# Order of GpSimd's products and the place of the skip term in a hybrid decoder step

**Profile.** One profiled execution on the slowest core, in us unless ns is written; L12 is line 12 of the kernel. 1 busy time (PEld: TensorE's weight loads), 2 busy tenths in 40 slices (PEclk: granted clock), 3 DMA queues, 4 the chain that ended last, 5 costly groups with the idle time before them and its releaser, 6 DMA issues. The chain is left out here.

```text
span 1364.4 us, 29707 instructions; the slowest of 8 cores (1360.4 to 1364.4 us)
## 1 busy us (share of the span) xinstructions
PE 1106.2 (81%) x7767; PEld 640.2 (47%) x7767; DVE 902.9 (66%) x1735; ACT 848.8 (62%) x1866; POOL 445.5 (33%) x935
## 2 busy tenths in 40 slices
PE   0243777878888888878888758999999999999997
PEld 0222445555555565556556433444444444445543
DVE  0123568877787877878877741894598389638862
ACT  1033677766777676677767641885588388737741
POOL 6004233243343333433342510861163055103310
PEclk9985799899999889999999979999999999989999
DMA  8982111112121211111211982991400230030002
GB/s 146 161 143 85 48 40 36 52 65 69 36 68 48 71 64 37 67 64 55 71 55 57 167 164 67 180 156 36 151 1 2 93 93 1 17 131 21 14 27 93
DMA packets 55880, 100.62 MB, mean 74 GB/s; under 512 B 8257, under 2 KB 35833, under 8 KB 55604
## 3 DMA queue, kind: packets, MB, share of 16 engines
q1 hardware_dynamic: 34788, 67.58, 15.4%
q0 software_dynamic: 20832, 30.07, 15.1%
q10 hardware_dynamic: 96, 1.08, 0.3%
HBM read 104.09 MB, written 25.76 MB: 95 GB/s over the span
## 5 line engine op out<-in xcount | busy, mean ns | idle before, releaser
L2176 PE MATMUL ps<-hnA,WA 128*128 128x512 bf16 x1408 | 311.8, 382 | 8.0 <-DVE hnA L1941 5.6
L1934 DVE SCALAR_TENSOR_TENSOR A<-R,vecB,A 128x512 f32<-128x512 f32 x352 | 243.3, 746 | 36.2 <-ACT A L2080 29.0
L2176 PEld LDWEIGHTS ps<-hnA,WA 128*128 128x128 bf16 x1408 | 136.7, 98 | 172.3 <-issue 14.2
L738 PE MATMUL ps<-hnA,WA 128*128 128x256 bf16 x1280 | 174.8, 283 | 32.1 <-ACT zy L1199 19.5
L1383 DVE SCALAR_TENSOR_TENSOR Acc<-Rst,vecA,Acc 128x256 f32<-128x256 f32 x384 | 164.4, 493 | 25.8 <-ACT Acc L1100 19.4
L2063 POOL COPY halo<-R 128x2 f32<-128x2 f32 x176 | 82.4, 468 | 286.3 <-ACT R L2079 280.9
L1989 PE MATMUL ps<-w_dn_sb,actT 128*128 128x512 bf16 x704 | 155.3, 379 | 1.6 <-DVE actT L1925 1.6
L738 PEld LDWEIGHTS ps<-hnA,WA 128*128 128x128 bf16 x1280 | 124.6, 101 | 65.6 <-issue 42.4
L1616 POOL COPY Rst<-halo 128x3 f32<-128x3 f32 x128 | 31.3, 246 | 340.8 <-DVE Acc L1383 325.3
L2079 ACT ACTIVATE R<-ps 128x512 f32<-128x512 f32 x176 | 105.2, 598 | 55.2 <-PE ps L2176 42.4
L2080 ACT ACTIVATE A<-ps,vecB 128x512 f32<-128x512 f32 x176 | 136.1, 774 | 0.0
(11 more groups left out here) (260 smaller groups left out, 2020.9 us busy)
## 6 DMA issues: line engine op xcount, KB each, us to landing
WA<-w_up POOLq DMA_DIRECT2D x10, 1024.0 KB, 19.4
xin<-x_p SPq DMA_DIRECT2D x16, 512.0 KB, 3.9
xres<-x_p SPq DMA_DIRECT2D x16, 512.0 KB, 4.7
x2s<-xres SPq DMA_DIRECT2D x16, 512.0 KB, 2.7
WA<-x2s SPq DMA_DIRECT2D x16, 512.0 KB, 4.7
y_p<-WA SPq DMA_DIRECT2D x16, 512.0 KB, 2.7
Hs<-st_ssm SPq DMA_DIRECT2D x48, 128.0 KB, 2.1
ssm_s<-Hs SPq DMA_DIRECT2D x48, 128.0 KB, 1.7
```

The source lines that it names most:

```text
L738: m = e.matmul(ps[:, bank, 0:T1], w_x_sb[:, kc, col:col + 128], hnT[t % 2][:, kc, :], start=kc == 0, stop=kc == 7)
L1934: e.scalar_tensor_tensor(At(half, fc), Rt(half, fc)[:, k:k + T2], fw(k, cc), At(half, fc), ALU.mult, ALU.add).then_inc(*up_dve.did(t, fc, ...
L2176: m = e.matmul(ps[:, 2 * half + fc % 2, :].rearrange("p (a b) -> p a b", a=2), w_up_of(kc, cc), hnA[:, :, kc, :], start=kc == 0, stop=kc == 7)
```

**Starting point.**

- time, median of 3 runs (lowest to highest): 1367.4 us (1365.51 to 1368.38)
- profiled execution: time, span of the slowest core: 1365.9 us, 1364.4 us
- spans of the 8 cores: 1360.4 to 1364.4 us
- TensorE busy, share of the span: 1106.2 us, 81%
- VectorE: 902.9 us, 66%
- ScalarE: 848.8 us, 62%
- GpSimd: 445.5 us, 33%
- mean granted TensorE clock of the slowest core: 0.953

**Reference program.**

```python
hn = rmsnorm(x, norm1_w)
z, xbc, dt_raw, v = split(hn @ w_in)              # 1536, 2048, 24, 512 columns
xbc = silu(causal_dwconv(xbc, conv_w, conv_b))    # width 4
xs, bm, cm = split(xbc)                           # 24 heads x 64, 4 groups x 64, 4 groups x 64
dt = softplus(dt_raw + dt_bias); a = -exp(a_log)
# chunks of 128 positions: acum = cumsum(dt * a) inside a chunk
y_diag = (C B^T * decay * dt, causal) @ xs        # inside the chunk
y_off  = exp(acum) * (C @ h_in)                   # from the state before the chunk
h      = exp(acum_end) * h_in + B^T @ (decay_to_end * dt * xs)
y = y_diag + y_off + d_skip[head] * xs            # the skip term D x
y = grouped_rmsnorm(y * silu(z))
x = x + concat(y, pool_mixer(v)) @ w_out          # means over 2, 4, 8, 16 positions
u = causal_dwconv(rmsnorm(x, norm2_w) @ w_up)     # width 3, 2 x 2816 columns
x = x + (silu(gate) * val) @ w_down
y_prompt = rmsnorm(x, final_norm_w)
```

**Change tried.** Three things are changed. In `yadd_mm` the product of the identity with xD is replaced by eight products per third, one for each head: a constant diagonal matrix with that head's D, 128 x 128 in bf16, times the head's 64 columns of x_tok. The 24 diagonal matrices are made once, at the start of the mixing stage, by 24 VectorE instructions in place of one copy; the xD multiplication and its buffer go, and the waits that stood before it stand on TensorE. On GpSimd `weigh_x` and `state_terms` 1 stand directly behind `decay_state` in all slots, ahead of every copy, and `state_terms` 2 follows the third load instead of the fifth. The scratch for the descriptors of dynamic DMAs is set to 8192 bytes per partition; without the argument the program took its default size.

```diff
--- before.py
+++ after.py
@@ -60,7 +60,7 @@
 
 
 def build_pass(table):
-    nc = bass.Bass("TRN2", target_bir_lowering=False)
+    nc = bass.Bass("TRN2", target_bir_lowering=False, dynamic_dma_scratch_size=8192)
 
     def dram(name, shape, kind, dt=F32):
         return nc.dram_tensor(name, list(shape), dt, kind=kind).ap()
@@ -636,8 +636,7 @@
     CBsb = sb(pst, "CBsb", [128, 4, 128], BF16)
     EM = [sb(pst, f"EM{i}", [128, 4, 128], BF16) for i in range(4)]
     y1b = sb(pst, "y1b", [128, 2, 512], BF16)
-    xD = sb(pst, "xD", [128, 2, 512], BF16)
-    D16 = sb(pst, "D16", [128, H], BF16)
+    diagD = sb(pst, "diagD", [128, H, 128], BF16)
     ss = [sb(pst, f"ss{i}", [128, 5]) for i in range(2)]
     prime = sb(pst, "prime", [128, 1])
     H32 = sb(pst, "H32", [128, 768])
@@ -796,12 +795,18 @@
         def yadd_mm(e, c, b):
             if not is_chunk(c):
                 return
-            wait(e, ssd_dve, c, "xD", b)
+            t, j = c // 2, c % 2
+            if c == 0 and b == 0:
+                e.wait_ge(*init_dve.total())
+            if j == 0:
+                wait(e, chan_act, t, "tok", b)
             wait(e, ssd_dve, c, "y1b", b)
             n = 3 * c + b
-            e.matmul(ps[:, y_bank(c, b), :], identb[:], xD[:, n % 2, :], start=True, stop=False, skip_group_check=True)
-            e.matmul(ps[:, y_bank(c, b), :], identb[:], y1b[:, n % 2, :], start=False, stop=False,
+            e.matmul(ps[:, y_bank(c, b), :], identb[:], y1b[:, n % 2, :], start=True, stop=False,
                      skip_group_check=True).then_inc(*ssd_mm.did(c, "yadd", b))
+            for h in range(8 * b, 8 * b + 8):
+                e.matmul(ps[:, y_bank(c, b), h % 8 * 64:(h % 8 + 1) * 64], diagD[:, h, :],
+                         x_tok[t % 2][:, j, h * 64:(h + 1) * 64], start=False, stop=False, skip_group_check=True)
 
         def ydiag_mm(e, c, k):
             if not is_chunk(c):
@@ -1338,12 +1343,6 @@
             n = 3 * c + b
             wait(e, ssd_mm, (n - 2) // 3, "yadd", (n - 2) % 3)
             wait(e, y_dve, c - 1, "sq", 3)
-            wait(e, chan_act, t, "tok", b)
-            if n == 0:
-                e.wait_ge(*init_dve.total())
-            e.tensor_tensor(xD[:, n % 2, :].rearrange("p (h d) -> p h d", d=P),
-                            x_tok[t % 2][:, j, b * 512:(b + 1) * 512].rearrange("p (h d) -> p h d", d=P),
-                            heads(D16[:, 8 * b:8 * b + 8], 8), ALU.mult).then_inc(*ssd_dve.did(c, "xD", b))
             wait(e, ssd_mm, c, "yoff", b)
             wait(e, ssd_act, t, "sm")
             e.tensor_tensor(y1b[:, n % 2, :].rearrange("p (h d) -> p h d", d=P),
@@ -1554,7 +1553,9 @@
 
         @block.vector
         def _(e):
-            e.tensor_copy(D16[:], D_bc[:]).then_inc(*init_dve.did())
+            for h in range(H):
+                m = e.tensor_scalar(diagD[:, h, :], ident[:], D_bc[:, h:h + 1], None, ALU.mult)
+            m.then_inc(*init_dve.did())
             for c in SLOTS:
                 chunk_scales(e, c)
                 y_off(e, c, 0)
@@ -1700,22 +1701,18 @@
                 n0 = 16 * t + 8 * j if t is not None else 0
                 ng = 8 if t is not None else 0
                 decay_state(e, c)
-                if j:
-                    weigh_x(e, c)
+                weigh_x(e, c)
+                state_terms(e, c, 1)
                 for i in range(10):
                     if i < ng:
                         history_save(e, n0 + i)
                         history_load(e, n0 + i + 4)
-                    if i == 0 and j == 0:
-                        weigh_x(e, c)
                     if i == 0 and c == NCH - 2:
                         load_up(e, 2)
                     elif i == 0 and c == NCH - 1:
                         wait(e, proj_mm, "z", NCH - 2, 2)
                         load_up(e, 5)
-                    if i == 1:
-                        state_terms(e, c, 1)
-                    elif i == 4:
+                    if i == 2:
                         state_terms(e, c, 2)
                     for n in ((0, 3, 4), (1, 2, 5), (6, 7), (8, 9), (), (), (), (), (), ())[i]:
                         window_sum(e, c, n)
```

**Forecast.** The prediction took waits between engines in the mixing stage, with GpSimd's order late, as the bound. Odd slots 22.2, even 21.0, slots 13 to 15 3.2, start minus 0.5: 45.9 us, so 1321.5 us median; range 1292 to 1348.

**After the run.** Change in run time: -3.5%.

| kernel | time, median | fastest to slowest | ratio to before, 95% interval |
|---|---|---|---|
| before | 1366.45 us | 1365.24 to 1368.38 | |
| after | 1319.1 us | 1316.1 to 1407.92 | 0.9645 [0.9616, 0.9674] |

The changed kernel is 3.5% faster, some 48 us. Its profiled execution took 1317.09 us with a span of 1315.4 us on core 3; the spans of the eight cores go from 1307.6 to 1315.4 us, their granted clocks from 0.952 to 0.960. The busy times hardly move: TensorE 1097.6 us (1106.2 before), VectorE 901.1 (902.9), GpSimd 455.1 (445.5). What moves is who waits.

What follows compares the result with a forecast made beforehand.

Steps and rivals of the forecast that it cites:

- The forecast case: Whole kernel: the summed gains arrive as worked out, 1303 to 1338 us, chance 0.55.
- What bounds the kernel: Mixing stage: no engine is full; waits between fixed-order engines set it, with GpSimd's order late.
- Even slots, 3.0 us: Even slots 0 to 12: 3.3 us gained from earlier GpSimd work, less 0.3 for the front half.
- What the early weigh_x costs: Even slots' front half: weigh_x beside mix 2 and the scalings slows VectorE, net 0.3 us; 2.1 without cover.
- Odd slots, 3.7 us: Odd slots 1 to 11: 2.6 us from shorter waits at steps 1 and 2, 1.1 from the skip term.
- Slots 13, 14, 15, 3.2 us: Last mixing slots: gains of 1.7, 0.6 and 0.9 us.
- Tap 3 as next limit: Convolution (2,3): ScalarE's tap 3 cuts the gain to 2.6 us in even slots, about 2.2 in odd.
- Diagonal matmuls: TensorE's skip term: 27 ns each, 0.65 us against 0.64, no change; by the skill's weight-load figure 31 us more.
- Start: Mixing stage's start: 24 constant products take 4.8 us (8.6 at most) within VectorE's 9.76 us idle; 0.5 lost.
- Ring: Smaller scratch for dynamic DMA descriptors: 0 us taken, bounds 0 to 20.
- FFN keeps its length: FFN, from 851 us to the end: untouched by the change, so its length should stay.
- Signs: Trace marks foretold: L1675 wait under 15 us, residual wait near 3, mix 1 and 2 over 2, slot pairs 74 to 75.

Runs made afterwards that it cites:

- experiment 1: The kernel before with GpSimd's new order alone (weigh_x and state_terms early), xD products staying on VectorE and the 16 KB ring: 1335.05 us, ratio 0.9763.
- experiment 5: The changed kernel with state_terms 1 and 2 back at their old late places, weigh_x staying early: 1338.6 us, ratio 0.9811.
- experiment 6: The kernel before with state_terms 1 and 2 moved early alone, weigh_x at its old places, xD on VectorE, 16 KB ring: 1322.45 us, ratio 0.9712.
- experiment 4: The changed kernel with weigh_x of even slots back behind the first save and load, state_terms 1 staying early: 1315.44 us, ratio 0.9625.
- experiment 11: The changed kernel with even slots' weigh_x late, odd slots' window sums 6 to 9 earlier, and ScalarE's tap 3 ahead of SiLUs 0 and 1: 1321.34 us.
- experiment 8: The changed kernel with one identity matmul of 512 columns replacing each eight diagonal matmuls, leaving out the factor D: 1315.06 us, ratio 0.9634.
- experiment 3: The kernel before with the 8 KB scratch for dynamic DMA descriptors alone: 1367.51 us, ratio 1.000.
- experiment 2: The changed kernel with GpSimd's order as in the kernel before, so the diagonal-matmul skip term and 8 KB scratch alone: 1367.75 us, ratio 1.002.

**Why the prediction was right, and where it was not.**

The time: 1321.5 us predicted, 1319.1 measured; for the profiled execution 1320.0 and 1317.1. The forecast case is what happened, but several of its terms had the wrong size, and the clock is missing from it.

- **What bounds the kernel**: right. Experiments 1, 5 and 6 show the order of GpSimd's work to be the larger cause, and the engines' busy times stayed.
- **Even slots, 3.0 us**: at full clock 3.4 (38.67 to 35.27), in slot 10, on which it was worked out, 3.1. The two terms hold as well: from VectorE's first operation on the chunk (xD before, y1b now) to the start of convolution (0,1) slot 10 took 12.96 us and takes 13.16, 0.2 more where 0.3 was put, and from there to the next chunk 25.46 and now 22.12, 3.3 less as put. Of the kernel before:

```profile
589.49 0.69 DVE L1344 TENSOR_TENSOR xD<-x_tok,D 128x512 bf16<-128x512 bf16 x1
...
602.45 2.46 DVE L1383 SCALAR_TENSOR_TENSOR Acc<-Rst,vecA,Acc 128x256 f32<-128x256 f32 x6
```

- **What the early weigh_x costs**: too low. The 0.3 us holds for VectorE's front half, but against leaving it late weigh_x costs 0.66 us per even slot, or 0.88 with xD (experiments 4 and 6). The prediction set the stretch of mask 2 and the scalings off against VectorE's own idle time alone; TensorE also waited, 0.25 us and then 0.92 for masks that came later, against none and 0.21 with weigh_x late. The stretch came as foretold for the mask (2.38 us, 2.25 in the earlier trace rows). For the scalings (1.90, 2.29 in the earlier trace rows) weigh_x is not the neighbour that the prediction names, neither in slot 14 before nor in slot 10 now. In slot 14 it had ended at 756.93, and the scalings began at 757.13 and ran beside two window sums:

```profile
754.17 2.76 POOL L1630 TENSOR_TENSOR xw<-x_tok,w 128x1536 bf16<-128x1536 bf16 x1
...
757.84 1.36 POOL L1659 TENSOR_TENSOR SA<-V 128x270 f32<-128x270 f32 x2
```

- **What in even slots gives it**: the prediction treated the two moves as one. Each alone brings a large part of it (experiments 5 and 6), and the product alone is better than both.
- **Odd slots, 3.7 us**: at full clock 3.3 (42.42 to 39.08), of which the order gives 2.3 (experiment 1; 2.6 predicted) and the skip term 1.0 on top of it (1.1 predicted). Over all slots it is only 2.7, since 28 instead of 13 were hit by the lower clock.
- **Even slots over all**: 4.3 us, more than the 3.4 at full clock, since 25 were hit before and none after. That the shares of even and odd slots came out the other way round, 28 and 16 us for 21.0 and 22.2 (slot 0 with the even ones), is the clock in its larger part. That these two misses nearly cancel in the time is luck. The step that missed is reading the granted clock in slots 10 and 11 alone, 1.00 both the earlier trace rows, and taking it for the stage's.
- **Slots 13, 14, 15, 3.2 us**: slot 13 1.2 shorter (1.7 predicted) and slot 14 1.2 (0.6), means of the cores; at full clock, on five cores, slot 13 went from 38.7 to 37.0, the 1.7 foretold. Slot 15, put at 0.9, gave nothing: its first y1b comes 47.2 us earlier, the FFN's first matmul 46.8.
- **Tap 3 as next limit**: right in part. VectorE waits 1.98 us for it in slot 10. But it is no fixed point in time, as the prediction took it, and it can't be moved by its place (experiment 11).
- **Diagonal matmuls**: right. 29 ns each for 27, and experiment 8 shows no cost. For weight loads the Trainium skill, page "TensorE: Matmul & The Clock Gate", section "LDWEIGHTS (loading the stationary operand)", gives about 107 ns for 128 columns. The trace is near it, with 98 ns for which a load is busy. It does not bear out the step from there to the prediction's estimate of 31 us more, that this time comes on top of each matmul: the next one starts after 29 ns all the same.
- **Start**: right in its result, wrong in its size. The 24 products took 9.75 us, more than the 8.6 put as the most, beside GpSimd's memsets, and yet left 1.00 us of VectorE's idle time before the next instruction. Nothing was lost, with little to spare:

```profile
107.52 9.75 DVE L1557 TENSOR_SCALAR diagD<-ident,D_bc 128x128 bf16<-128x128 f32 x24 [0.84 <-PEq L339]
118.27 0.69 DVE L1443 TENSOR_TENSOR hnA<-ps,vecA 128x512 bf16<-128x512 f32 x1 [1.00 <-PE ps L888]
```

- **Ring**: right, 0 (experiment 3).
- **FFN keeps its length**: wrong by 4.4 us of 452.5, to the good. It goes with the granted clock, 3 to 4 us at the lower level instead of 6 to 10, and not with its work.
- **Signs**: the wait for the product fell to 1.4 us (under 15 foretold), the residual's is gone (near 3), mask 1 in odd slots takes 3.39 us (over 2), slots 10 and 11 together last 76.1 us on core 3 and 74.7 on core 4, at 74 to 75 foretold. One sign of being wrong showed too: the granted clock, 1.00 in slots 10 and 11, fell in slot 11 on four of the eight cores, to 0.92 on core 3. It cost the 1.4 us between the two cores.

**What to carry to other kernels.**

Where an engine waits for another that is mostly idle, look at what stands ahead of the awaited operation in that engine's list, and try moving that operation alone: here the small product brought all of the order's gain, and the large one that moved with it cost time, though it gains when it moves without the product (experiment 5 against 2). Relieving an engine gave nothing while it still waited for the same event (experiment 2: 0 us; after the wait was gone, the same edit gave 12 to 16 us, from experiment 6 to 4 and from 1 to the changed kernel). Before taking a slot as a sample, read its granted clock in all slots and on all cores: an idle stretch of 1.8 us on TensorE was paid once as a wait and, in half of the odd slots 3 to 11, again at the lower clock behind it.

**What I had not expected of the hardware.**

- TensorE's clock fell behind some idle stretches of an odd slot and not behind equal ones on another core (1.80 and 0.85 us of idle on core 3, 1.81 and 0.89 on core 4 in slot 11; the first fell, the second did not). The slot was 1.4 us longer on core 3. In the kernel before, even slots with 3 to 4 us at the lower level lasted 40.2 us, with 6 to 7 us 41.7, without any 38.7.
- 24 products of 128 columns that turn f32 into bf16, on VectorE beside GpSimd's memsets and first state products, took 9.75 us, 0.41 each. What each would take alone no run shows.
- Moving four sums of 0.63 us each on an engine that is one third busy gave 12 us, the cheapest gain of the study.
